# Two-layer trunk with attention, pooling and experts: order of work at the dense layer's end and in attention

## The diff under test

The rows of the dense layer's hidden halves are padded from 272 to 288 elements, with 64 bytes ahead of them. In the dense layer's last pair VectorE's split of the second last weight tile moves behind the pair's hidden low half and additions. The second last down product runs its four input tiles in the outer loop and its four results in the inner one, and waits for the last pair's hidden halves only from the third input tile on. Layer 1's sum of squares moves on TensorE behind the first q tile. In both layers the fourth z tile and the fourth pooled tile move behind the head products of their step. At the end, one filler product replaces four.

```diff
+ROW = 288
...
-            ff_hi = r2.enter_context(nc.sbuf_tensor("ff_hi", [P, 4, 2, L], F32R))
-            ff_lo = r2.enter_context(nc.sbuf_tensor("ff_lo", [P, 4, 2, L], F32R))
+            r2.enter_context(nc.sbuf_tensor("space4", [P, 16], F32))
+            ff_hi = r2.enter_context(nc.sbuf_tensor("ff_hi", [P, 4, 2, ROW], F32R))[:, :, :, 0:L]
+            ff_lo = r2.enter_context(nc.sbuf_tensor("ff_lo", [P, 4, 2, ROW], F32R))[:, :, :, 0:L]
...
-                if l:
-                    square_sum(2 * l)
...
-                    if l == 0 and gg == 0:
-                        square_sum(0)
+                        if gg == 0 and c == 1 - l:
+                            square_sum(2 * l)
...
                     elif s == 4:
                         z_tile(l, 2)
-                        z_tile(l, 3)
                     elif s == 5:
                         pooled_tile(l, 2)
-                        pooled_tile(l, 3)
                     for d in pool_tiles(l, s)[-1:]:
                         pool_tile(l, d)
                     if s:
                         heads_out(l, s - 1)
+                    if s == 4:
+                        z_tile(l, 3)
+                    elif s == 5:
+                        pooled_tile(l, 3)
...
             def down(n, a, g):
 
                 whi, wlo = weights(g, "p (d f m) -> p d f m", d=4, f=4)
+                q = 2 * n + a
+                if q == 2 * STEPS - 2:
+
+                    for f in range(4):
+                        pe.wait_ge(ff_lo_ready, 2 * n + 1 + f // 2)
+                        for d in range(4):
+                            if f == 0:
+                                pe.wait_ge(down_added, 4 * (q - 1) + d + 1)
+                            slot, c = (2 * n + f // 2) % 4, f % 2
+                            m = split_product(bank[:, 4 + d, 0:L], whi[:, d, f], wlo[:, d, f],
+                                              ff_hi[:, slot, c, :], ff_lo[:, slot, c, :], f == 0, f == 3)
+                            if f == 3:
+                                m.then_inc(down_part if d < 3 else weights_done, 1)
+                    return
                 pe.wait_ge(ff_lo_ready, 2 * n + 2)
-                q = 2 * n + a
...
-            keep_clock(0, 4)
+            keep_clock(0, 1)
...
-                    if n:
+                    if n and pair < 2 * STEPS - 1:
                         split(g + 2 + AHEAD)
                     hidden_rest(pair)
                     if n:
                         add_down(pair - 2, g + 2)
+
+            split(MIX1 - 1)
             split(MIX1)
             add_down(2 * STEPS - 2, MIX1 - 2)
```

## The program it belongs to

```python
for layer in range(2):
    xn = rmsnorm(h, norm_mix_g[layer])
    proj = xn @ w_in[layer]                      # q | k | v | pooling channels u
    a = chunk_window_attention(q, k, v, attn_sinks[layer])
    p = multiscale_pool(u, pool_w[layer], pool_scale[layer])
    h = h + concat([a, p]) @ w_out[layer]
    xn = rmsnorm(h, norm_ffn_g[layer])
    if layer == 0:
        f = (silu(xn @ w_gate) * (xn @ w_up)) @ w_down
    else:
        f = moe_swiglu(xn, ...)                  # top 2 of 8 experts
    h = h + f
return rmsnorm(h[:, 16:], final_norm_g)
```

## Where the time went without the edit

| what | value |
|---|---|
| time, median of 3 runs (lowest, highest) | 1420.92 us (1420.82, 1422.94) |
| the profiled execution's own time | 1422.45 us |
| its span | 1420.7 us |
| TensorE products busy | 1400.8 us (99%) |
| VectorE busy | 1141.2 us (80%) |
| ScalarE busy | 935.1 us (66%) |
| mean granted TensorE clock | 0.999 |

### One profiled run, no edit

How to read it: one execution, slowest core, us unless ns; L and a number is a source line. 1 busy time by engine, 2 the same in 40 slices (tenths; PEclk the granted TensorE clock), 3 DMA queues, 4 the chain that set the end, 5 groups by cost and what they waited for, 6 DMA issues and landing times.

```text
span 1420.7 us, 21185 instructions
## 1 busy us (share of the span) xinstructions
PE 1400.8 (99%) x7850; PEld 1215.1 (86%) x7850; DVE 1141.2 (80%) x992; ACT 935.1 (66%) x813; POOL 34.7 (2%) x56
## 2 busy tenths in 40 slices
PE   8999999999999999999999999999999999999997
PEld 7899999999888888888888888888888888888886
DVE  7776655556767888898898889888889888888987
ACT  5554333335457777777777777777777777777775
POOL 3000000000001000000000000000000000000000
PEclk9999999999999999999999999999999999999999
DMA  9334544454424999999999999999999999999993
GB/s 361 144 121 161 184 169 174 175 178 149 149 90 170 366 379 361 394 362 379 344 361 373 373 392 373 374 335 373 376 364 393 374 343 363 380 377 370 376 372 128
DMA packets 61329, 425.52 MB, mean 300 GB/s; under 512 B 7360, under 2 KB 7360, under 8 KB 10816
## 3 DMA queue, kind: packets, MB, share of 16 engines
q1 hardware_dynamic: 59968, 419.59, 77.3%
q0 software_dynamic: 1280, 4.72, 1.5%
HBM read 418.51 MB, written 5.77 MB: 299 GB/s over the span
## 4 chain that ended last, share of the span: by engine, by line
PE 93%; DVE 3%; ACT 2%; issue 1%; DMA 0%; SPq 0%; DVEq 0%; ACTq 0%
PE bank L517 29%; PE bank L519 29%; PE bank L518 29%; PE bank L913 2%; DVE w_lo L1304 1%; PE bank L844 1%; ACT w_hi L970 1%; PE bank L696 1%; PE bank L679 1%; DMA raw<-w_mix 0%; PE bank L668 0%; DVE xn_lo L1310 0%; PE bank L525 0%; ACT prob L1011 0%; PE bank L786 0%
## 5 line engine op out<-in xcount | busy, mean ns | idle before, releaser
L1304 DVE TENSOR_TENSOR w_lo<-raw,w_hi 128x2048 fp32r<-128x2048 f32 x394 | 896.3, 2289 | 187.6 <-ACT w_hi L970 186.2
L970 ACT ACTIVATE w_hi<-raw 128x2048 fp32r<-128x2048 f32 x394 | 753.6, 1915 | 147.9 <-PE bank L519 147.1
L517 PE MATMUL bank<-w_hi,xg_hi 128*128 128x512 f32 x896 | 354.6, 396 | 1.7 <-DVE w_lo L1304 1.7
L519 PE MATMUL bank<-w_hi,xg_lo 128*128 128x512 f32 x896 | 349.4, 390 | 0.0
L518 PE MATMUL bank<-w_lo,xg_hi 128*128 128x512 f32 x896 | 348.7, 389 | 0.0
L519 PEld LDWEIGHTS bank<-w_hi,xg_lo 128*128 128x128 f32 x896 | 168.2, 188 | 36.1
L517 PEld LDWEIGHTS bank<-w_hi,xg_hi 128*128 128x128 f32 x896 | 168.3, 188 | 35.5 <-DVE w_lo L1304 2.5
L518 PEld LDWEIGHTS bank<-w_lo,xg_hi 128*128 128x128 f32 x896 | 168.5, 188 | 33.3
L517 PE MATMUL bank<-xn_hi,w_hi 128*128 128x272 f32 (+1 forms) x608 | 178.6, 294 | 2.3 <-DVE w_lo L1488 1.1
L517 PE MATMUL bank<-w_hi,ht_hi 128*128 128x512 f32 x448 | 176.3, 394 | 0.0
L519 PE MATMUL bank<-xn_hi,w_lo 128*128 128x272 f32 (+1 forms) x608 | 175.6, 289 | 0.0
(11 more groups left out here) (201 smaller groups left out, 1198.1 us busy)
## 6 DMA issues: line engine op xcount, KB each, us to landing
raw<-w_moe SPq DMA_DIRECT2D x336, 1024.0 KB, 7.3
raw<-w_ffn SPq DMA_DIRECT2D x42, 1024.0 KB, 4.8
raw<-w_mix SPq DMA_DIRECT2D x16, 1024.0 KB, 5.3
h_t<-x_t SPq DMA_DIRECT2D x4, 272.0 KB, 5.6
raw<-w_mix SPq DMA_DIRECT2D x4, 256.0 KB, 6.1
raw<-w_mix SPq DMA_DIRECT2D x2, 512.0 KB, 8.2
acc<-h_tok POOLq DMA_DIRECT2D x1, 1024.0 KB, 11.0
h_tok<-acc SPq DMA_DIRECT2D x1, 1024.0 KB, 8.4
```

Of the source, the lines that this page charges most:

```text
L517: pe.matmul(o, a_hi, b_hi, start=start, stop=False)
L519: return pe.matmul(o, a_lo, b_hi, start=False, stop=stop)
L970: act.activation(w_hi[:, g % SPLIT, :], raw[:, g % RAW, :], ACT.Copy).then_inc(hi_ready, 1)
L1304: dve.tensor_tensor(w_lo[:, g % SPLIT, :], raw[:, g % RAW, :], w_hi[:, g % SPLIT, :].bitcast(F32), ALU.subtract).then_inc(lo_ready, 1)
```

## Expected

TensorE, busy 99% of the span, was taken to bound the kernel. Terms: 1.6 + 0.8 + 0.9 - 1.2 - 0.4 = 1.7 us gained, 1420.9 - 1.7 = 1419.2 us; range 1417.0 to 1420.9.

## Measured

Run time stayed within half a per cent, down by 0.16%.

The changed kernel took 1419.5 us (median of 20 runs, 1418.5 to 1421.89). The kernel before, run beside it, took 1421.97 us (median of 20 runs, 1420.82 to 1424.62). The ratio is 0.9984, with a 95% interval of 0.9978 to 0.9990: between 1.4 and 3.1 us faster, a change of under 0.2% by its middle.

A forecast was written before the change was run, and what follows sets the result against it.

The forecast's parts named there:

- Dense layer's end: End of the dense layer: TensorE's 1.4 us wait behind a VectorE split goes, with a little restart cost; 1.6 us gained.
- Sum of squares: Layer 1's sum on TensorE: its 0.8 us wait goes, input being ready behind a q tile of almost 3 us; 0.8 us gained.
- The end: Kernel's close: with one filler product, half the scatter runs earlier and the additions begin right behind; 0.9 us gained.
- Fourth z tile: Attention, both layers: head products put ahead wait about 1.05 us for turned probabilities, in place of 0.44; 1.2 us lost.
- Fourth pooled tile: Attention, both layers: 0.5 us wait goes, but the next step's first pooled product waits for its read-outs; 0.4 us lost.
- Padded rows: Dense layer's hidden halves: padding changes no rate that can be seen; zero gain.
- The way to the other side: Dense layer's gain eaten by a later wait for split weights, attention loss staying: 1421.5 us; slower was given 0.03.

## Looking back

### Why the prediction was right in its time and sign, and where its steps missed

The main cause first. TensorE is busy for 99% of the span, so only its stops and the tail count. The change took away a wait at the dense layer's end (1.7 us with its restart), one at the sum of squares (1.1 us) and a hold-up at the end (1.0 us), its padded rows gave about 0.6 us, and the two moves in attention took 1.8 us back. With the two moves undone and all else kept, the kernel took 0.9969 of the time before in place of 0.9984, and TensorE's trace was 1.84 us shorter. The measured gain is 2.3 us by the ratio and 2.5 us by the traces; 1.7 us were forecast. The forecast time, 1419.2 us against 1419.5 measured, is nearer than that by luck: it set out from 1420.9 us, where the kernel before, with more runs, has a median of 1421.97, and this 1.1 us nearly cancels the 0.8 us by which the gain was forecast too small. Behind these 0.8 us, the padded rows were missed by 0.6 us, the sum of squares by 0.3 us and, the other way, the fourth z tile by 0.2 us.

- Dense layer's end, forecast 1.6 us: 1.83 us by the shift, of which about 0.15 us belongs to the padding (192 products at 0.77 ns). The mechanism held. Of the two edits made for it, the order on VectorE did all of it: with the down product put back into its old order nothing changed to 0.05 us, since the last hidden low half is ready 2.9 us ahead of that product in any case.
- Sum of squares, forecast 0.8 us: 1.12 us. The wait of 0.8 us is gone, and with it 0.3 us around it (the two rows of the sum itself started 0.33 us apart behind the wait, now 0.23). No run had this edit alone. For the dense layer a restart had been allowed for, here it was not.
- The end, forecast 0.9 us: 0.97 us, both in the whole change and with one filler product in place of four as the only edit.
- Fourth z tile, forecast 1.2 us lost: 1.41 us (0.70 and 0.71). The direction was right: the head products, put ahead of the tile, waited 0.99 and 1.12 us where the tile had waited 0.31 and 0.44. But the reason was given by half. The prediction named ScalarE's copy of the turned probabilities, behind two z tiles. VectorE's copy of the other half ends 0.08 us later in layer 1 and 0.05 us earlier in layer 0. In the timeline of the kernel before it ended at 393.86, where ScalarE's ended at 393.76: counted from VectorE's, the forecast wait of 1.05 us would have come to about 1.1 us, as measured. With ScalarE's copy alone put first, the fourth z tile moved up by 0.14 us in one layer and by 0.02 us in the other; with both put first, by 0.84 us in each.
- Fourth pooled tile, forecast 0.4 us lost: 0.41 us (0.27 and 0.14), and the new wait of 0.46 us stands at the first pooled product of the next step, for the low half of that tile, as forecast.
- Padded rows, forecast zero, because no change of rate could be seen: about 0.6 us. This step failed. With the padding as the only edit, the starts of the products that read these rows went from 126.08 to 125.31 ns apart (125.29 in the whole change), while products on unpadded rows stayed at 126.05 to 126.10 ns, and the dense layer took 0.59 us less. 0.77 ns can't be seen in one row of the trace, but 672 products make it 0.52 us. Why products on padded rows follow each other more closely stays open.
- The way to the other side, a later wait for split weights in the dense layer, did not come: both late splits end at 342.55, ahead of the products that need them, and TensorE's waits for splits of whole weight tiles sum to 1.7 us before and after. The 1421.5 us put beside it stood without a sum: the forecast's own terms give 1420.8 us without the 1.6 us of the dense layer's end, and 1421.6 us without the sum of squares' 0.8 us as well.

The Trainium skill ("TensorE: Matmul & The Clock Gate", section "Architectural detail: the array is 16× 32×32, not 1× 128×128") states that ScalarE and VectorE work off their queues strictly in order. The traces agree: ScalarE's copy, whose input was there at 389.2, ran at 390.60, behind the z copies listed ahead of it, and 0.84 us sooner when it was listed ahead of them.

### What to carry to other kernels

Before a product is moved ahead of one that waits, look up when its own inputs are ready: a wait of 0.44 us was traded for one of 1.12 us. Look at all of the copies that feed it, on each engine; the profile names the one that it takes to be last, and a second one may end 0.1 us away, so taking the first away gains next to nothing (0.14 and 0.02 us here). Where one engine is busy for 99%, the difference of two traces at the same product, taken stretch by stretch, resolves tenths of a microsecond that the timed runs can't.

### What the runs showed of the hardware that was not expected

Padding the rows of a moving operand (the one that streams through TensorE, here the hidden halves) from 272 to 288 float32 elements, with 64 bytes ahead, brought products on them from 126.08 to 125.31 ns apart, at a granted clock of 1.00 in both. The Trainium skill ("TensorE: Matmul & The Clock Gate", section "Wait — 56ns, not 53.3ns?") states N / 2.4 GHz + about 2.5 ns between starts for back-to-back products on a warm array; for 272 columns that would be an estimated 115.8 ns. The products here, in a float32 format, lie 9.5 to 10.3 ns above it, padded or not, and the measurement decides.

The start of the program varies by itself. The first sum of squares, ahead of which all these kernels run the same instructions, came between 21.41 and 23.05 us in the eight traces, as the loads of the input and the first weights landed sooner or later. That is 1.6 us, two thirds of what the change is worth, so spans of single runs can't be compared without taking it out.
